# A hybrid decoder step on one core: the convolution stage computed on another layout and with another end, and a beginning in another order

**Profiler page.** How to read it: one execution, slowest core, us unless ns; L and a number is a source line. 1 busy time by engine, 2 the same in 40 slices (tenths; PEclk the granted TensorE clock), 3 DMA queues, 4 the chain that set the end, 5 groups by cost and what they waited for, 6 DMA issues and landing times.

```text
span 3132.1 us, 50780 instructions
## 1 busy us (share of the span) xinstructions
PE 2935.1 (94%) x18494; PEld 2773.5 (89%) x18494; DVE 1613.3 (52%) x2077; ACT 1023.5 (33%) x1214; POOL 352.2 (11%) x649
## 2 busy tenths in 40 slices
PE   7998349899999999999899999998999999999997
PEld 4775239899999999999688888998999999999997
DVE  1899974744443344444645454455644433344444
ACT  2000134533333333333423223344433333333333
POOL 2888840000000000000000000000000000000000
PEclk9999669999999999999899999999999999999999
DMA  5433214354444444444334353543444444444442
GB/s 157 123 121 95 66 54 148 110 162 147 147 152 150 148 149 148 152 148 149 100 103 139 114 157 106 167 135 128 146 150 148 150 151 148 148 150 151 147 149 93
DMA packets 370467, 423.28 MB, mean 135 GB/s; under 512 B 27035, under 2 KB 298115, under 8 KB 370019
## 3 DMA queue, kind: packets, MB, share of 16 engines
q1 hardware_dynamic: 363680, 399.61, 40.3%
q0 software_dynamic: 5744, 22.21, 2.4%
q10 hardware_dynamic: 960, 0.38, 0.1%
HBM read 409.22 MB, written 14.31 MB: 135 GB/s over the span
## 4 chain that ended last, share of the span: by engine, by line
PE 83%; POOL 6%; DVE 5%; issue 3%; ACT 1%; DMA 1%; ACTq 0%; POOLq 0%; DVEq 0%; SPq 0%
PE PS L1306 26%; PE PS L1307 25%; PE PS L1308 25%; POOL y_pair L456 3%; POOL prod L453 3%; DVE branch L933 2%; PE PS L1304 1%; PE PS L1516 1%; PE PS L1533 1%; DVE lo L838 1%; PE PS L1510 0%; DMA vrows<-in_mlstm_g_norm 0%; PE PS L1339 0%; DMA x_rows<-in_x_sample 0%; PE PS L1471 0%
## 5 line engine op out<-in xcount | busy, mean ns | idle before, releaser
L838 DVE TENSOR_TENSOR lo<-raw,hi 128x1024 fp32r<-128x1024 f32 x688 | 842.8, 1226 | 1141.2 <-ACT hi L557 1141.2
L1306 PE MATMUL PS<-xh,hi 128*128 128x320 f32 x4096 | 1279.1, 312 | 56.3 <-issue 35.9
L1307 PE MATMUL PS<-xl,hi 128*128 128x320 f32 x4096 | 1271.3, 310 | 0.0
L1308 PE MATMUL PS<-xh,lo 128*128 128x320 f32 x4096 | 1270.7, 310 | 0.0
L557 ACT ACTIVATE hi<-raw 128x1024 fp32r<-128x1024 f32 x688 | 725.5, 1058 | 1188.5 <-PE PS L1308 1188.5
L1306 PEld LDWEIGHTS PS<-xh,hi 128*128 128x128 f32 x4096 | 774.1, 189 | 74.9 <-issue 48.9
L1307 PEld LDWEIGHTS PS<-xl,hi 128*128 128x128 f32 x4096 | 774.4, 189 | 0.0
L1308 PEld LDWEIGHTS PS<-xh,lo 128*128 128x128 f32 x4096 | 774.1, 189 | 0.0
L1306 PE MATMUL PS<-hh,hi 128*128 128x320 f32 x1408 | 435.1, 309 | 0.0
L1307 PE MATMUL PS<-hl,hi 128*128 128x320 f32 x1408 | 435.1, 309 | 0.0
L1308 PE MATMUL PS<-hh,lo 128*128 128x320 f32 x1408 | 435.1, 309 | 0.0
(11 more groups left out here) (262 smaller groups left out, 1309.9 us busy)
## 6 DMA issues: line engine op xcount, KB each, us to landing
raw<-in_ffn_w_gate SPq DMA_DIRECT2D x352, 256.0 KB, 2.9
raw<-in_ffn_w_up SPq DMA_DIRECT2D x352, 256.0 KB, 3.0
raw<-in_ffn_w_down SPq DMA_DIRECT2D x352, 256.0 KB, 3.3
raw<-in_conv_w_pw SPq DMA_DIRECT2D x192, 256.0 KB, 2.9
raw<-in_mlstm_w_v SPq DMA_DIRECT2D x64, 256.0 KB, 3.1
raw<-in_mlstm_w_out SPq DMA_DIRECT2D x64, 256.0 KB, 3.3
raw<-in_mlstm_w_q SPq DMA_DIRECT2D x64, 128.0 KB, 2.2
raw<-in_mlstm_w_k SPq DMA_DIRECT2D x64, 128.0 KB, 2.3
```

The lines of the kernel that those rows point to most:

```text
L838: v.tensor_tensor(lo[:, slot, :, :], raw[:, slot, :, :], hi[:, slot, :, :].bitcast(F32), ALU.subtract).then_inc(lo_done, 1)
L1306: mm(out, hi[:, slot, kk, cols], rhs_hi[:, k, :], start=begin, stop=False, skip_group_check=True)
L1307: mm(out, hi[:, slot, kk, cols], rhs_lo[:, k, :], start=False, stop=False, skip_group_check=True)
L1308: ins = mm(out, lo[:, slot, kk, cols], rhs_hi[:, k, :], start=False, stop=end, skip_group_check=True)
```

**Old kernel.**

| | before |
|---|---|
| median of 3 runs | 3132.92 us |
| lowest and highest | 3129.46 and 3135.32 us |
| the profiled execution | 3133.55 us |
| its span, first to last instruction | 3132.1 us |
| mean granted TensorE clock | 0.972 |
| PE, DVE, ACT, POOL busy | 94%, 52%, 33%, 11% of the span |

**Task.**

```python
def conv_mixer(x, past_u, w_pw1, b_pw1, w_dw, b_dw, ln_g, ln_b, w_pw2, b_pw2):
    a, g = jnp.split(_dense(x, w_pw1) + b_pw1, 2, axis=-1)
    u = a * jax.nn.sigmoid(g)
    u_full = jnp.concatenate([past_u.astype(u.dtype), u], axis=1)
    y = lax.conv_general_dilated(
        u_full, w_dw[:, None, :], window_strides=(1,), padding='VALID',
        dimension_numbers=('NWC', 'WIO', 'NWC'), feature_group_count=D_MODEL) + b_dw
    y = jax.nn.silu(layer_norm(y, ln_g, ln_b))
    out = _dense(y, w_pw2) + b_pw2
    return out, u_full[:, -CONV_STATE:]
```

**Modification.**

**Layout and engines.** A tile's `u` is laid out anew by ACT (`lay_window`) in `u_win`, 38 rows of 40 lanes: 32 lanes are stretches of 8 prompt columns with the 30 before them, 8 lanes are the sample sequences. A tap j is then one instruction over 320 contiguous columns that start at row j. DVE does all taps of both prompt and samples; POOL only adds to the two sums. There are three windows (`WSLOTS`), so window c may be laid when tile c-3 is done (`conv_done`). The result in `branch` is in the order (row, lane); silu writes it back in column order, to `sq` instead of `branch`. DVE does the last 5 taps (`LATE`) of a group after it has read the next group's banks. The loop over groups is written out in full.

**End.** The last group of pw1 loads its weights as 128-column pieces, four units for tile 14 and then four for tile 15 (`tail_weights`), so tile 14 can be read half a group earlier. ACT makes 28 diagonal matrices of tap weights (`lay_diags`), and PE does 8 of tile 14's taps and 20 of tile 15's as products with them (`PE_TAPS`); DVE does the rest and adds PE's part (`tail_join`). The sums over features of the two last tiles are made on PE. The new cache is turned in 16 products instead of 32.

**Beginning.** SP no longer waits between the halves of x. POOL waits for x before it loads the cache, and copies the cache to the output after the squares' sums. PE turns 4 tiles of x, then the vectors, and the other 12 before the units of group 0; the tap weights are turned before unit 1, and the cache before units 2 to 7.

```diff
-                if k == 0:
-                    sp.wait_ge(vec_in, 16 * len(vec_dmas))
...
+            g.memset(accA[:, :], 0.0).then_inc(sums_clear, 1)
+            pool.wait_ge(x_in[1], 16 * 3)
             pool.dma_start(cache_rows[:, :, :], cache_conv[0].rearrange("(r b) t d -> (b t) r d", r=2)).then_inc(cache_in, 16)
-
-            pool.dma_start(conv_sample[0, :, 0:TAIL - L, :], cache_conv[0, :, L:TAIL, :]).then_inc(stored, 16)
-
-            g.memset(accA[:, :], 0.0).then_inc(sums_clear, 1)
...
-                        step(g.tensor_tensor(product(j), u_pair[:, 0:n, :, j:j + L], wide(w_pair[:, j, 0:n]), ALU.mult))
...
-                        step(g.tensor_tensor(y, product(j - 1), wide(b_pair[:, 0:n]) if j == 1 else y, ALU.add))
...
+            def lay_window(c):
+
+                if c >= WSLOTS:
+                    act.wait_ge(conv_step, conv_done(c - WSLOTS))
+                grid = u_win[:, c % WSLOTS, :].rearrange("p (t l) -> p t l", l=LANES)
+                past = bass.AP(tensor=u_prm, offset=c * (TAIL + TP), ap=[[C * (TAIL + TP), P], [1, WIN], [L, TP // L]])
+                s.activation(grid[:, :, 0:TP // L], past, ACT.Copy)
+                s.activation(grid[:, :, TP // L:LANES], u_smp[:, c, :, :].rearrange("p b t -> p t b"),
+                             ACT.Copy).then_inc(u_laid, 1)
+
+            def lay_windows(local):
+
+                act.wait_ge(banks_read, local + 1)
+                for i in range(2):
+                    lay_window(local * 2 + i)
...
-                        if prompt:
-                            out, u = branch[:, c, 0:TP], u_prm[:, c, j:j + TP]
-                        else:
-                            out, u = branch[:, c, TP:T].rearrange("p (b t) -> p b t", b=B), u_smp[:, c, :, j:j + L]
...
+                        out, u = branch[:, c, :], u_win[:, c % WSLOTS, j * LANES:j * LANES + T]
...
+            def conv_tail():
+
+                g = C // 2 - 1
+                conv_taps(g - 1, range(0, W - LATE))
+                tail_glu_in(0)
+                conv_taps(g - 1, range(W - LATE, W - LATE + 1))
+                tail_glu_out(0)
+                conv_taps(g - 1, range(W - LATE + 1, W))
+                taps = W - PE_TAPS[0]
+                for j in range(2):
+                    tail_tap(0, j)
+                tail_glu_in(1)
+                for j in range(2, 5):
+                    tail_tap(0, j)
+                tail_glu_out(1)
+                for j in range(5, taps):
+                    tail_tap(0, j)
+                for j in range(W - PE_TAPS[1]):
+                    tail_tap(1, j)
+                tail_join(0)
+                tail_join(1)
+
+            def conv_group(local):
+
+                if local:
+                    conv_taps(local - 1, range(0, W - LATE))
+                glu_in_part(local, local)
+                glu_out_part(local)
+                if local:
+                    conv_taps(local - 1, range(W - LATE, W))
...
+                    s.activation(xh[:, 2 * j:2 * j + 2, :], sq[:, j % 2, :, :], ACT.Copy).then_inc(prep_hi, 1)
...
+                for d, j in tail_taps(i):
+                    ins = mm(PS[:, i, 0:T], diag(d), u_win[:, c % WSLOTS, j * LANES:j * LANES + T],
+                             start=j == W - PE_TAPS[i], stop=j == W - 1, skip_group_check=True)
...
+            pe.wait_ge(conv_sum, 2 * (C - 2) + 2)
+            sum_over_features(PS[:, 2, 0:T], accA[:, :], start=True, stop=False)
+            sum_over_features(PS[:, 3, 0:T], accB[:, :], start=True, stop=False)
+            pe.wait_ge(tail_out, 1)
+            sum_over_features(PS[:, 2, 0:T], branch[:, C - 2, :], start=False, stop=False)
+            pe.wait_ge(conv_sq, C - 1)
+            sum_over_features(PS[:, 3, 0:T], sq[:, 0, 0, :], start=False, stop=False)
```

More of the change, by code:

```diff
@@ L362, in _ @@
                     first = 1
-                with sp.Fori(first, p.groups // per) as it:
+                with sp.Fori(first, p.groups // per - (p.name == "pw1")) as it:
                     for r in range(per):
@@ L366, in _ @@
                             load(p, it * per + r, j, r * p.units + j, it * (per * p.units) + (p.unit0 + r * p.units + j))
+                if p.name == "pw1":
+                    for j in range(p.units):
+                        load(p, "tail", j, j, UNSPLIT - p.units + j)
             for k in range(C // 4):
@@ L681, in _ @@
             before = preps("pw1", [lambda: stat_rx(1, 0)])
-            for j in range(C // 2):
-                before[j].append(lambda j=j: cache_turn(j))
+            for w, turns in CACHE_TURNS.items():
+                before[w] += [lambda j=j: cache_turn(j) for j in turns]
             window(first, 0, split, before)
             p = first
-            with act.Fori(1, p.groups - 1) as w:
-                window(p, w, split, {0: [lambda: glu(w - 1)], p.units: [lambda: conv_squares(w - 1)]})
@@ L706, in ln_root @@
-            def ln_root():
-                act.wait_ge(ln_step, LN_VAR)
-                s.activation(root[:, :], root[:, :], ACT.Sqrt, bias=eps[:, 1:2]).then_inc(stat_root, 1)
+            for w in range(1, p.groups):
+                glu(w - 1)
+                lay_windows(w - 1)
+                if w > 1:
+                    conv_squares(w - 2)
+                if w == p.groups - 2:
+                    lay_diags()
+            p = ph["pw2"]
+            glu_one(0)
+            act.wait_ge(tail_u, 1)
@@ new lines, in _ @@
+            lay_window(C - 2)
+            for j in range(2):
+                split(p, 0, j, p.unit0 + j)
+            conv_squares(first.groups - 2)
+            glu_one(1)
+            act.wait_ge(banks_read, first.groups)
+            lay_window(C - 1)
+            for b in range(B):
+                s.activation(u_new[:, :, b * L:(b + 1) * L], u_smp[:, :, b, TAIL:TAIL + L], ACT.Copy)
+            s.activation(u_new[:, :, TS:TS + TAIL], u_prm[:, :, TP:TP + TAIL], ACT.Copy).then_inc(u_packed, 1)
@@ L710, in _, with split_third @@
+            def split_third():
+                act.wait_ge(tail_mm, 2)
+                split(p, 0, 2, p.unit0 + 2)
             before = preps("pw2")
-            before[0] = [lambda: glu(first.groups - 1), lambda: conv_squares(first.groups - 2), u_copies,
-                         lambda: conv_squares(first.groups - 1), ln_root] + before[0]
+            before[0] = before[0] + [split_third]
+            for k in range(C // 4):
+                before[k + 1] = before[k + 1] + [lambda k=k: u_copy(k)]
@@ L1415, in _ @@
             group(p, 1)
-            with pe.Fori(2, p.groups) as g:
+            with pe.Fori(2, p.groups - 1) as g:
                 group(p, g)
-            p = ph["pw2"]
+            g = p.groups - 1
+            pe.wait_ge(banks_read, g - 1)
+            for j in range(p.units):
+                slot, half = j % SLOTS, j // 4
+                pe.wait_ge(raw_in[slot], landed(p, g * 2 + half, slot))
+                quads = raw[:, slot, :, :].rearrange("p k (r n) -> p (k r) n", r=2)
+                for m in range(2):
+                    for kk in range(4):
+                        k = 4 * (j % 4) + kk
+                        ins = mm(PS[:, BANKS + 2 * half + m, 0:T], quads[:, kk, m * P:(m + 1) * P], xg[:, k, :],
+                                 start=k == 0, stop=k == C - 1, skip_group_check=True)
+                    if j == p.units - 1 and m == 0:
+                        ins.then_inc(bank_done, BANKS - 1)
+                ins.then_inc(units_used, 1)
@@ L1440, in ffn @@
+            group(p, 0, prep_windows("pw2"))
+            pe.wait_ge(u_copied, C // 4)
+            with pe.Fori(1, p.groups) as g:
+                group(p, g)
             def ffn(l, no):
```

332 lines of the change are left out of this document (185 added, 147 removed).

**Effect.** New time over old: 0.978, so faster.

The changed kernel takes 3061.74 us, median of four runs (3059.94 to 3066.08); before it was 3131.22 (3129.46 to 3135.32, four runs). The ratio is 0.978, with a 95% interval of 0.9768 to 0.9793. The forecast was 3062, with a range of 3046 to 3084. The profiled execution took 3062.59 us, with a span of 3061.1.

What follows compares the result with a forecast made beforehand. DVE's convolution taps were taken as the bound, with PE idle before pw2 and at the beginning. Gains of 61.1 (to the first normalised pair), 2 (pw2) and 8 (beginning), 71.1 us off 3133.55, gave 3062, range 3046 to 3084.

Steps and rivals of the forecast that it cites:

- E: End of group 0's products in pw1, 78.4 us before; forecast 71.1 from the working, 8 us gained taken.
- a group on DVE: DVE's time for one convolution group: reads, writes, taps, sums and waits, 36.4 us against 42.4 before.
- wait for the window: DVE's wait in each later group for ACT to lay the odd tile's window before the late taps: 1.2 us.
- group 0's wait for both windows: In the first group nothing covers ACT's laying of the two windows, so DVE waits 3.3 us.
- G: DVE's read of tile 14, at the start of the convolution's end; forecast 253.7 us after group 0's products end.
- tail to the joins: DVE's remaining work on tiles 14 and 15, from tile 14's read through two joins: 30.7 us.
- joins to normalised: After the last join: PE's feature sums, root, table load, inverse and normalising of pw2's first pair, 9.4 us.
- slow taps: Rival: DVE's taps slow for another reason than POOL, 0.71 us each, 106 us more, 3168 us; chance 0.06.
- strided copies are slow: Rival: ACT's stepped window copies double, 13.2 us, and the stepped silu costs 4.5 us, 3080 us; chance 0.25.
- the forecast's own case: The main forecast, window copies at contiguous pace, 1.23 and 0.43 us: 3062 us, 3050 to 3076; chance 0.60.
- small waits: Allowance for minor DVE waits within each convolution group: 0.3 us.
- splits done ahead: In pw2's first two units, two ACT weight splits made early: 2 us gained, bounds 0 and 3.5.

Runs made afterwards that it cites:

- Experiment 4: Changed kernel with 31 unused products a tile added on POOL: 3138.52 us; or with POOL's sums narrowed from 320 to 8 columns: 3045.71 us.
- experiment 1: Changed kernel with its beginning put back: transfers and PE's order 3074.28 us, transfers alone 3075.35 us, PE's order alone 3068.91 us.
- kernel without a step: Changed kernel with the silu ahead of pw2 reading and writing contiguously, output in the wrong order: 3058.94 us, ratio 0.9773.
- experiment 7: Changed kernel plus fourth window, 14 late taps, token order put right on DVE, and unused PE products in early waits: 3043.12 us, ratio 0.9735.

**Why the prediction was right, term by term.**

| term | forecast | measured |
|---|---|---|
| E (beginning) | 8 gained | 13.0 gained |
| a group on DVE | 36.4 | 37.0 |
| of it: four sums | 2.5 | 2.5 |
| of it: wait for the window | 1.2 | 2.64 |
| group 0's wait for both windows | 3.3 | 6.0 |
| G | E + 253.7 | E + 259.5 |
| tail to the joins | 30.7 | 29.7 |
| joins to normalised | 9.4 | 7.5 |
| normalised | E + 293.8 | E + 296.7 |
| pw2, to the last `xl` | 2 gained | 3.8 lost |
| sum | 71.1 | 67.4 to the last `xl` |

**The mechanism was right.** One step carries the result: the taps were slow because of POOL and not in themselves. It rested on two taps at the end and one row of another stage, and held at once: taps in pairs cost 23.84/52, 0.46 us. Experiment 4 shows it from both sides. The rival on the other side, slow taps, is out.

**Too small: the beginning.** The bounds were right (3 to 11 for a landing of 22 to 14), the choice between them was not: the vectors landed at 13.98, which by that working gives 11. The other 2 come from "twelve tiles of x at 0.92", a price from the earlier trace rows for a PE that had been idle; ten of them stand inside the group, where a tile costs 0.5, 4.2 us less in all. Against that stands the first unit's 6.32 us instead of 4.32. The forecast said of PE's new order only that what goes is waiting; experiment 1 shows that it is worth 5.5 us, and only with the new transfers.

**Too small: the copies.** This step failed: "Copies of 1024 and 240 take 1.06 and 0.37, 0.88 ns an element, so these take 1.23 and 0.43". Rows of contiguous copies were carried over to one that steps. That strided copies are slow was a rival at 0.25, and of its two parts the mechanism is true: the six groups and group 0 lost 11.6 us to it (the rival said 13.2), the silu 3.3 (it said 4.5). Its time of 3080 is still wrong, since the rest came out better than the forecast. The other way round, with contiguous reads, the forecast's own case, the kernel takes 3048.5, just outside the 3050 to 3076 that the prediction gave to that case. The strides cost 13 us, and everything else, the clock of the profiled executions included, came out as much better than forecast: that is the luck in the number.

**A group's rest too large.** With contiguous reads, and so the forecast's own wait, a group takes 35.6 and not 36.4, and from E to G it is 247.9 instead of 253.7. The taps cost 0.459 instead of 0.465 (0.3 us in a group), and the "small waits" of 0.3 are not there. In group 0 the reads begin 3.5 us behind E and not 4.0.

**The end.** The tail's 30.7 was good to 1 us, and PE's share of it was on the good side of its bounds: all products are done 0.9 us before DVE asks. "Four sums over features on PE, idle again, at 1.25 each" was wrong: PE comes straight from its taps and takes 0.54 for each, 2.6 us less for the four; 0.7 of that is lost again on the way from the sums to the normalised pair, and 1.9 remain.

**Pw2.** The 2 us of the splits done ahead did not come (0.5 lost, by the kernel without a step): PE's first product starts 3.6 us after the normalised pair, and started 3.0 after it; and the second split in line still waits for the first unit, at half pace.

In sum, against the forecast: +5.0 for the beginning, +5.8 for the groups' rest, +1.0 for the tail and +1.9 behind the joins, -11.6 for the windows and -5.8 in pw2. That is 3.7 us less gained than forecast. The clock gave 3.2 us back in the profiled execution, in a stage that the change doesn't touch; between the medians the difference is 69.5 instead of 71.1, and the sum had been taken from an execution that lay 2.3 us above the median of before (3133.55 against 3131.22).

**What to carry to other kernels.**

When a row is carried over to an operation that isn't in the trace, its access pattern must be the same and not only its size: in this kernel a step of 32 bytes or more cost about 1 ns an element on either side, on ACT and on DVE. When a change frees an engine, ask which transfer the next start waits for: here a new order of instructions was worth nothing until the transfers were reordered. And a forecast that lands on the microsecond says little about its terms; only the points in between (E, G, the joins) showed that four of them were off by 2 to 12 us.

**What the runs showed of the hardware.**

- A step costs ScalarE about the same on the read (2416 ns at 32 bytes) as on the write (2558 ns at 160 bytes, against 1252 ns for 1216 elements of four bytes), and costs VectorE too (1.44 us against 0.82 for 640 elements).
- In the changed kernel TensorE works at half pace up to 23 us (a tile's turns take 0.91 us, later 0.5), and the trace has no record of the granted clock before that; the 1.00 that the profile's column shows there is no measurement. Products that nobody needs make the turns fast. Fifteen microseconds of turns back to back, in another kernel, did not.
- After four tiles' turns and 0.7 us without work the granted clock fell from 1.00 to 0.50 (experiment 7).
- A POOL sum of 320 columns cost VectorE 0.62 us of its 0.89 to 1.02. A POOL product of 128 columns cost 0.19 of 0.58. Beside the sums about one tap goes through for each sum, in 1.10 to 1.15 us instead of 0.54.
- Between executions of the same code one stretch of 33.5 us takes 36.7 (six of fourteen profiles), and in just these six the granted clock falls to 0.50 for another 6.8 us. That is 0.1% of this kernel.
